# A decoder layer on eight cores: an input stage reordered, weights loaded at other times, a tile's transposes put one tile on

## The diff under test

In `gmlp`, `ssq_mm` is issued ahead of the step's projection instead of behind it. `elem` becomes a generator with three parts; between them the step now puts the scale of the norm (`sq_rstd`) and the pieces of `own_xn` or `prev_xn`, which stood behind the whole of `elem`. In step 0 the second tile's work is put behind `v_mm(0)`. The second, third and fourth weight units of the first group wait for certain pieces of x or of the gain to have landed, and the small constants are loaded after the first tile is normalised. In `o_stage` two weight units that have a place of their own (`WX`) are loaded in the third chunk instead of ahead of the first, the gain `GFF` in the first chunk instead of behind the last, and the reads of `oscr` stand ahead of those of x. In `front`, `h2` is cut into the normalisation (`h2x`) and the transposes (`h2t`): a tile's quarters 0 and 1 are transposed behind the next tile's second chunk, and quarters 2 and 3 behind the first chunk of the tile after that.

```diff
+    def const_loads():              # the six loads of constants, called in gmlp behind own_xn(0, q)
-    def gelu2(dst, ps_ap, ps_r):
+    def gelu2a(ps_ap, ps_r):        # Square, DVE product; returns tmp
+    def gelu2b(tmp, dst, ps_ap, ps_r):   # Tanh, DVE product
...
-            tmp = gelu2(gv, PS[b][:, :], ("ps", b))
+            tmp = gelu2a(PS[b][:, :], ("ps", b))
+            yield
+            gelu2b(tmp, gv, PS[b][:, :], ("ps", b))
+            yield
...
-        units["v"] = [ring_load(w_v[i], r=[xq.r] if i == 0 else ()) for i in range(4)]
+        gates = [A(XT[0].r[1] + 12288, 1024), A(GAIN.r[1] + 12288, 1024), A(XT[1].r[1] + 4096, 1024), A(XT[1].r[1] + 4096, 1024)]
+        units["v"] = [ring_load(w_v[i], r=[gates[i].r]) for i in range(4)]
         own_sq(0)
-        own_xn(0)
+        sq_rstd(0)
+        for q in range(4):
+            own_xn(0, q)
+        const_loads()
         own_tps(0)
-        own_sq(1)
-        own_xn(1)
...
-            if s < 7:
+            if 0 < s < 7:
                 own_tps(s + 1)
             if 11 <= s < 43:
                 prev_tp(s - 11)
+            for q in sqs:
+                ssq_mm(*q)
             if r < 8:
...
                 proj(3 + h, units["u"], HT2, R2, h)
-            for q in sqs:
-                ssq_mm(*q)
+            if s == 0:
+                own_sq(1)
+                sq_rstd(1)
+                for q in range(4):
+                    own_xn(1, q)
+                own_tps(1)
+                own_sq(2)
             for m in mixes:
                 mix_elem(*m)
-            if s > 0:
-                elem(s - 1)
+            ph = elem(s - 1) if s > 0 else iter(())
+            next(ph, None)
+            if s < 6:
+                sq_rstd((s + 2) % 2)
+                own_xn(s + 2, 0)
+                own_xn(s + 2, 1)
+            if 10 <= s < 42:
+                if s % 4 == 2:
+                    sq_rstd((s - 10) // 4 % 2)
+                prev_xn(s - 10)
+            next(ph, None)
+            if s < 6:
+                own_xn(s + 2, 2)
+                own_xn(s + 2, 3)
+            next(ph, None)
             for m in pend_mix:
                 mix_mm(m[0], m[1])
...
-            if s < 6:
-                own_xn(s + 2)
-            if 10 <= s < 42:
-                prev_xn(s - 10)
...
@@ o_stage
-        for i in range(2):
-            S.op("pool", ... dma_start(out=WX[i].ap, in_=w_o[28 + i]) ...)
...
+            if c == 2:
+                for i in range(2):
+                    S.op("pool", ... dma_start(out=WX[i].ap, in_=w_o[28 + i]) ...)
...
                 gpm_load(1)
+                dma_in(GFF, gff_d, "gff")
...
-        dma_in(GFF, gff_d, "gff")
+        for tg in range(2):
+            for q in range(3):
+                o_load(tg, q)
         for t in range(4):
             x_piece(t)
-        o_loads(0)
-        o_loads(1)
@@ ffn, front
+                cc(t, 6)
+                if t > 1:
+                    h2t(t - 2, 2)
+                    h2t(t - 2, 3)
+                cc_ev(t, 6)
+                if t:
+                    h2x(t - 1, 0)
+                    h2x(t - 1, 1)
+                cc(t, 7)
+                if t:
+                    h2t(t - 1, 0)
+                    h2t(t - 1, 1)
+                    h2x(t - 1, 2)
+                    h2x(t - 1, 3)
+                cc_ev(t, 7)
+                x1(t)
```

More of the change, by code:

```diff
@@ L347, in build_program @@
     xload(x_own, 1, 1)
[L348 to L353, removed]
+    def const_loads():
+        cload(TRI.ap, tri_d, TRI.r)
+        cload(WST.ap.rearrange("p (h t) -> p h t", t=128), wsT_d, WST.r, "wst")
+        cload(BSP.ap[0:16, :], bsp_d, BSP.r, "bsp")
+        cload(BSP.ap[32:48, :], bsp_d, BSP.r, "bsp2")
+        cload(pv.ap, pv_d, pv.r, "pv")
+        cload(flag.ap[:, 0:1], flag_d, flag.r, "flag")
     for c, v in ((C_EPS, EPS), (C_EPS4, 4 * EPS), (C_ONE, 1.0), (C_Q, 0.25)):
@@ L410, in gelu2 @@
         stt(tmp.ap, tmp.ap, C1, ps_ap, ALU.add, ALU.mult, [tmp.r, ps_r], [tmp.r])
+        return tmp
+    def gelu2b(tmp, dst, ps_ap, ps_r):
         act(tmp.ap, tmp.ap, AF.Tanh, [tmp.r], [tmp.r])
         stt(dst.ap, tmp.ap, 1.0, ps_ap, ALU.add, ALU.mult, [tmp.r, ps_r], [dst.r])
-        return tmp
     def proj(bank, unit, ht, base, half):
@@ L483, in own_sq, with own_xn @@
                 sq_piece(t % 2, q, t % 2)
[L484 to L492, removed]
+        def own_xn(t, q):
+            xn_piece(t % 2, q, t % 2, XN4[q])
+            if t + 2 < 8:
+                xpiece(x_own, t + 2, t % 2, q)
+            else:
+                xpiece(x_prev, t - 6, t % 2, q)
         def own_tps(t):
@@ L508, in prev_sq @@
             sq_piece(i % 2, q, i % 2)
-            if q == 3:
-                sq_rstd(i % 2)
         def prev_tp(idx):
@@ L590, in elem @@
             if r < 8:
-                v_elem(hg, r)
+                yield from v_elem(hg, r)
                 if r == 7 and hg < 3:
@@ L596, in elem @@
                 gu = (GU_L if hg == 3 else GU)[h]
-                gelu2(gu, PS[3 + h][:, :], ("ps", 3 + h))
+                tmp = gelu2a(PS[3 + h][:, :], ("ps", 3 + h))
+                yield
+                gelu2b(tmp, gu, PS[3 + h][:, :], ("ps", 3 + h))
+                yield
                 pend_mix.append((hg * 4 + j, h, gu))
-        xq = A(XT[0].r[1] + 12288, 1024)
-        units["v"] = [ring_load(w_v[i], r=[xq.r] if i == 0 else ()) for i in range(4)]
+        gates = [A(XT[0].r[1] + 12288, 1024), A(GAIN.r[1] + 12288, 1024), A(XT[1].r[1] + 4096, 1024), A(XT[1].r[1] + 4096, 1024)]
+        units["v"] = [ring_load(w_v[i], r=[gates[i].r]) for i in range(4)]
         own_sq(0)
-        own_xn(0)
+        sq_rstd(0)
+        for q in range(4):
+            own_xn(0, q)
+        const_loads()
         own_tps(0)
-        own_sq(1)
-        own_xn(1)
         to_elem = []
@@ L636, in gmlp @@
             pend_mix.clear()
-            if s == 0:
-                own_sq(2)
-            if s < 6:
-                own_xn(s + 2)
-            if 10 <= s < 42:
-                prev_xn(s - 10)
             if s < 5:
@@ L790, in rglru @@
         for k in range(NSTEP):
+            if k < 3:
+                for q in pend_ssq:
+                    ssq_mm(*q)
+                pend_ssq.clear()
             pe0(k)
             if k < 3:
-                sqs = list(pend_ssq)
-                pend_ssq.clear()
                 mixes = list(to_elem)
                 to_elem.clear()
-                for q in sqs:
-                    ssq_mm(*q)
                 for m in mixes:
@@ L801, in rglru @@
                 if k == 0:
-                    g_elem(63)
+                    for _ in g_elem(63):
+                        pass
                 for m in pend_mix:
@@ L852, in o_stage @@
         pe1, a2, d2, a3 = rg
-        for i in range(2):
-            S.op("pool", lambda e, i=i: e.dma_start(out=WX[i].ap, in_=w_o[28 + i]), w=[WX[i].r], dma=("wx", i))
         def omm(u, i, tg, bank, first, last):
@@ L888, in o_stage @@
             us = [ring_load(w_o[c * 4 + i]) for i in range(4)]
+            if c == 2:
+                for i in range(2):
+                    S.op("pool", lambda e, i=i: e.dma_start(out=WX[i].ap, in_=w_o[28 + i]), w=[WX[i].r], dma=("wx", i))
             if c == 0:
@@ L940, in o_stage, with o_load @@
                 gpm_load(c + 2)
[L942 to L946, removed]
+        def o_load(tg, q):
+            p = OP[tg % 2 * 4 + q]
+            dma_in(p, oscr[tg * 128:(tg + 1) * 128, q * 1024:(q + 1) * 1024], ("opl", tg % 2, q),
+                   [("oscr", tg, c) for c in (2 * q, 2 * q + 1)])
         def cc(tg, c):
@@ L981, in x1, with h2x @@
             rstd_small(stc(c + 5), stc(c + 4), 1.0 / D, C_EPS, [("x1r", par)], [("x1r", par)])
-        def h2(tg, q):
+        def h2x(tg, q):
             par = tg % 2
-            c = 240 + par * 8
             op = OP[par * 4 + q]
@@ L988, in h2, with h2t @@
             xn = XNB[q % 2]
-            stt(xn.ap, op.ap, stc(c + 5), g.ap, ALU.mult, ALU.mult, [op.r, ("x1r", par), g.r], [xn.r])
-            tps(xn, 6 + q % 2)
+            stt(xn.ap, op.ap, stc(240 + par * 8 + 5), g.ap, ALU.mult, ALU.mult, [op.r, ("x1r", par), g.r], [xn.r])
+            if q < 3 and tg + 2 < 8:
+                o_load(tg + 2, q)
+        def h2t(tg, q):
+            tps(XNB[q % 2], 6 + q % 2)
             d = gflat(R1, tg, q)
             pcopy("act", d.ap, d.r, 6 + q % 2)
-            if q == 3 and tg + 2 < 8:
-                o_loads(tg + 2)
-        dma_in(GFF, gff_d, "gff")
         us7 = [[ring_load(w_o[24 + i]) for i in range(4)], list(WX) + [ring_load(w_o[30 + i]) for i in range(2)]]
+        for tg in range(2):
+            for q in range(3):
+                o_load(tg, q)
         for t in range(4):
             x_piece(t)
-        o_loads(0)
-        o_loads(1)
-        return cc, cc_ev, x1, h2
+        return cc, cc_ev, x1, h2x, h2t
     def x_piece(idx):
@@ L1031, in ffn @@
     def ffn(o):
-        cc, cc_ev, x1, h2 = o
```

(18 more changed lines are left out.)

## The computation

```python
h = rmsnorm(x, pre_mix_g)
u, v, gate, xr = split(einsum('bsd,de->bse', h, w_in))     # 4 x 2048 columns
y_a = gelu(u) * (W_s @ rmsnorm(gelu(v)) + b_s)             # causal, chunks of 128 positions, 16 heads
y_b = rglru(conv(xr)) * gelu(gate)                         # a scan along the sequence
y = einsum('bse,ed->bsd', concat(rmsnorm(y_a), rmsnorm(y_b)), w_out)
x = x + rmsnorm(y, post_mix_g)
h = rmsnorm(x, pre_ffn_g)
x = x + rmsnorm(einsum('bsf,fd->bsd', silu(h @ w_g) * (h @ w_up), w_ffn_out), post_ffn_g)
```

## Where the time went without the edit

| | us |
|---|---|
| median of 3 runs | 5701.7 (5698.17 to 5707.57) |
| profiled execution, its time | 5738.78 |
| its span (slowest core, core 7) | 5737.0 |
| shortest core of it (core 3) | 5666.6 |
| PE busy in the span | 5383.6 (94%) |
| DVE, ACT, POOL busy | 1211.6, 1191.6, 288.6 |

### One profiled run, no edit

One profiled execution on the slowest core, in us unless ns is written; L12 is line 12 of the kernel. 1 busy time (PEld: TensorE's weight loads), 2 busy tenths in 40 slices (PEclk: granted clock), 3 DMA queues, 4 the chain that ended last, 5 costly groups with the idle time before them and its releaser, 6 DMA issues.

```text
span 5737.0 us, 63322 instructions; the slowest of 8 cores (5666.6 to 5737.0 us)
## 1 busy us (share of the span) xinstructions
PE 5383.6 (94%) x24804; PEld 2430.1 (42%) x24804; DVE 1211.6 (21%) x1852; ACT 1191.6 (21%) x1842; POOL 288.6 (5%) x444
## 2 busy tenths in 40 slices
PE   4877899999899779999999999999999999999997
PEld 2333334444344334444444444444444444444443
DVE  4332225565512341111000000000110000011106
ACT  4343227777611340000000000000000000000003
POOL 0000000000000000000000000000000000000006
PEclk9787799999999889999999999999999999999999
DMA  6552543232375665767555644444784444377849
GB/s 184 119 119 64 115 85 61 54 65 51 72 155 127 176 164 120 161 156 162 128 121 116 130 79 76 75 79 96 170 180 91 80 74 76 72 156 169 166 105 321
DMA packets 204599, 684.39 MB, mean 119 GB/s; under 512 B 51952, under 2 KB 52368, under 8 KB 165520
## 3 DMA queue, kind: packets, MB, share of 16 engines
q0 software_dynamic: 54144, 372.27, 37.9%
q1 hardware_dynamic: 150160, 308.08, 16.8%
HBM read 935.33 MB, written 117.18 MB: 183 GB/s over the span
## 4 chain that ended last, share of the span: by engine, by line
PE 87%; DMA 4%; DVE 3%; ACT 3%; issue 2%; SPq 1%; DVEq 0%; another core or an unknown queue 0%; ACTq 0%; POOL 0%; POOLq 0%
PE ps L421 56%; PE ps L1157 20%; PE ps L862 7%; PE ps L534 3%; DVE SB L300 3%; ACT SB L297 2%; DMA SB<-x_own 1%; DMA oscr<-SB 1%; DMA SB<-yscr 1%; PE ps L439 1%; DMA out<-SB 1%; DMA yscr<-SB 1%; ACT SB L977 0%; SPq L294 0%; DMA SB<-out 0%
## 5 line engine op out<-in xcount | busy, mean ns | idle before, releaser
L421 PE MATMUL ps<-SB 128*128 128x512 bf16 x15104 | 3336.3, 384 | 26.0 <-DVE SB L300 26.0
L421 PEld LDWEIGHTS ps<-SB 128*128 128x128 bf16 x15104 | 1488.7, 99 | 1845.5 <-issue 161.2
L1157 PE MATMUL ps<-SB 128*128 128x512 bf16 x5504 | 1189.4, 379 | 8.2 <-DVE SB L303 8.2
L297 ACT ACTIVATE SB<-ps 128x512 f32<-128x512 f32 (+1 forms) x468 | 305.6, 660 | 3482.1 <-PE ps L421 2960.5
L1157 PEld LDWEIGHTS ps<-SB 128*128 128x128 bf16 x5504 | 538.2, 98 | 658.7 <-issue 10.5
L303 DVE TENSOR_TENSOR SB<-SB,ps 128x512 bf16<-128x512 f32 x172 | 118.3, 688 | 2556.6 <-PE ps L421 2552.2
L300 DVE SCALAR_TENSOR_TENSOR SB<-SB 128x512 f32<-128x512 f32 (+2 forms) x576 | 510.7, 903 | 345.3 <-ACT SB L297 253.2
L862 PE MATMUL ps<-SB 128*128 128x512 bf16 x2048 | 464.0, 390 | 30.3 <-DMA SB<-w_o 16.1
L297 ACT ACTIVATE SB<-SB 128x512 f32<-128x512 f32 (+1 forms) x448 | 309.8, 705 | 339.4 <-PE ps L430 208.0
L862 PEld LDWEIGHTS ps<-SB 128*128 128x128 bf16 x2048 | 204.1, 100 | 283.7 <-issue 57.3
L439 PE MATMUL ps<-SB 128*128 128x128 bf16 x768 | 78.9, 268 | 260.4 <-DVE SB L300 235.1
(11 more groups left out here) (64 smaller groups left out, 748.0 us busy)
## 6 DMA issues: line engine op xcount, KB each, us to landing
SB<-w_fi POOLq DMA_DIRECT2D x172, 1024.0 KB, 8.2
SB<-w_fm POOLq DMA_DIRECT2D x48, 1024.0 KB, 13.8
fscr<-SB SPq DMA_DIRECT2D x192, 256.0 KB, 9.5
SB<-w_fo POOLq DMA_DIRECT2D x48, 896.0 KB, 10.8
SB<-w_fo POOLq DMA_DIRECT2D x48, 768.0 KB, 6.3
SB<-x_own SPq DMA_DIRECT2D x64, 512.0 KB, 6.1
SB<-w_o POOLq DMA_DIRECT2D x32, 1024.0 KB, 9.1
SB<-fscr SPq DMA_DIRECT2D x128, 256.0 KB, 11.8
```

Source lines behind the costliest of these rows:

```text
L297: S.op("act", lambda e: e.activation(out=out, in_=in_, func=func, **kw), r=r, w=w)
L421: ins = e.matmul(PS[bank][:, :].rearrange("p (t n) -> p t n", n=128), lhsT=v[:, kc, :], rhs=ht[:, 4 * half:4 * half + 4, kc, :], start=(kc ...
L1157: ins = e.matmul(PS[bank][:, :], lhsT=abs_[k].ap[:, tg * 128:(tg + 1) * 128], rhs=v[:, k, :], start=(first and k == 0), stop=(last and k = ...
```

## Expected

Bound: ACT and DVE begin a step's work only after the covering projection, plus slow clock. Terms -159 - 33 - 57 = -249 on core 7, -284 without the 0.81 stretch; -267 taken: 5701.7 to 5435 us, range 5370 to 5530.

## On the chip

Run time went down by 4.4%.

The change takes the kernel from 5704.1 to about 5455 us: a ratio of 0.956 with an interval of 0.955 to 0.958, and in a second series 0.958 (0.957 to 0.960). That is 249 us less in the first series and 239 in the second, where the kernel before took 5693 us; 267 and 5435 us were forecast, with a range of 5370 to 5530.

A forecast was written before the change was run, and what follows sets the result against it.

The forecast's parts named there:

- Steps 7 to 63: First stage, ssq_mm ahead and gelu in parts: PE becomes the bound; 450 us at full clock, 535 on core 7.
- the 12 us allowed: Steps 7 to 63: allowance for weight units or hscr writes that come late, bounds nothing and 40 us.
- rival A: u steps: hscr's store, a late unit or ACT's list takes over from ysq; 83 us not won, 5518; chance 0.14.
- The first steps: Start of the first stage: first v_mm ends at 59 not 73, v_mm(7) begins near 146; -20 us, bounds -5 and -33.
- WX: Output stage's start: later WX loads free the ring loads and end POOL's 116.3 us wait; -33 us, bounds 0 and -38.
- front: Stretch before the dense projections: 227 us become 170 with a period of 20.5; -57 us, bounds -20 and -85.
- rival C: front: gains little, since DVE and ACT hold the period near 26; 5495 us; chance 0.06.
- B: First stage: the 0.81 clock covers it on the slowest core also in the runs; 5519 us; chance 0.13.
- D: rglru and all behind it: clock stays at 0.81 past the first stage on one core; slower, 6175 us; chance 0.03.

The follow-up runs named there:

- the move alone: Kernel before with only ssq_mm put ahead of the projection, also in rglru's first three steps: 0.977, 132 us less.
- the three orders of front: Changed kernel with three projections ahead of the last tile's transposes: 0.956; plus sixth chunk's evacuation ahead of copies, x ahead of second tile's reads: 0.954; plus fourth-quarter x1 in x's buffer: 0.953.
- the fourth quarter apart: Changed kernel with x1 of a tile's fourth quarter written to x's buffer, not over the row being stored: 0.957, no gain.
- the projections first: Changed kernel with three more projections of the first four tiles ahead of the last tile's transposes: 0.956, 12 us less.
- the kernel without the move: Changed kernel with ssq_mm put back behind the projection, all else kept: 0.976, 5564 us.

## Review

### Why the prediction was right, and where its sizes were off

*What bounds the kernel.* Right. `ssq_mm` behind the projection, with one `ysq`, tied ACT to the projection: taking away the wait by order gives 132 us, by a second buffer 129. That no edit can win from 900 us on goes too far: the two seams behind 1300 us in the table gave 28 and 36 on core 7.

*Steps 7 to 63.* Right in size: 450 us were forecast at a clock of 1.00, and core 3 took 455.5 (610.09 - 154.6). The piece came after 5.3 us and not 5.6, the chain after 5.9 and not 6.2. In place of the 12 us allowed stands one wait of 8.04 us and one of 1.35 behind it, while ACT waits 9.2 us for the store of hscr: rival A, once and not in 24 steps. The forecast did not say what the gelu parts are worth by themselves, and it looked for trouble at `sq_rstd`; without the parts, four of the five longest waits of the stage (4.6 to 4.8 us on core 3, with the move alone) stand at v steps that end a half.

*The first steps.* Direction right, -20 mis-sized: 10 to 14. The first v_mm ended at 62.4 and not 59, for the two units that are let out behind half of the second x tile (12.85 and 3.40 us), and a step took 13.9 us (145.07 - 75.73, over five) and not 13.5.

*WX.* -33 was forecast and 26 measured alone (28 on core 7 and 16 on core 3 in the whole). POOL's wait and the wait for w_o went as said; not 5 but 10.7 us of the 34.7 are still lost, for the last `pe1`'s chain (1.28, 0.60 and 4.24 us) and slow matmuls behind it, not for y.

*front.* The term that was most mis-sized: -57 forecast, 37 alone and 31 to 36 in the whole. The forecast also set 170 us against 227 counted from 1930.4, as if that were the end of the first tile's two chunks. The 1520 matmuls from the third weight unit to there (core 7 before) are six chunks of 256 less the 112 done ahead of them, and three pieces of 32, so the second tile's first piece is already in them:

```profile
1601.75 319.59 PE L862 MATMUL ps<-SB 128*128 128x512 bf16 x1480 [0.63 <-ACT SB L306]
1921.64 8.79 PE L862 MATMUL ps<-SB 128*128 128x512 bf16 x40 [0.30 <-DMA SB<-w_o]
```

Like for like, as in the table, 170 against 233.9 would have been -64. Measured on core 7 are 13.9 for the second tile's chunks, 11.5 of waiting, 128.9 for six periods and 44.0 for the last tile, 198.3 us, where the forecast had 14, nothing, 123 and 33. The period was right (20.2 us in the rows above against 20.5), so rival C, a period near 26, did not come; its 5495 also does not follow from the prediction's own bound for that period, -20, which makes 5472. Two other parts were not right. The first wait is still 11.54 us: the edit also moves x's pieces behind six reads in SP's queue, which the prediction did not count, and x1 waits 10.02 us for x. With x ahead of three of the reads (the three orders of front) that wait of DVE's is 5.31 us on core 7. And the last two tiles wait 10.27 and 15.37 us, where one wait of 8 was allowed. In 1785 to 1850 us DMA is what x1 of both tiles waits for (share by slice, then issues with KB and median us to landing):

```profile
DMA  0029786799999999997999999999998999960000
...
SB<-w_fi POOLq DMA_DIRECT2D x6, 1024.0 KB, 25.7
SB<-x_own SPq DMA_DIRECT2D x4, 512.0 KB, 29.2
SB<-oscr SPq DMA_DIRECT2D x3, 512.0 KB, 4.7
```

Six weight units go out between 1794 and 1808 us, and a piece of x that takes 6.1 us over the whole kernel takes 29.2; the three reads of oscr, issued from 1788 us on, just ahead of the units, took 4.7. The Trainium skill ("DMA: Bandwidth & Descriptors", section on queues, rings and completion order) says that each DMA engine takes packets from the queues that have work for it in turn. These rows fit that: the transfers of one queue are late while another's fill the engines. That taking one store out of the tile's chain can't help there by itself, while work that doesn't need the tile does, is what the fourth quarter apart and the projections first show.

*The clock and the sum.* In the rows above neither B nor D came: 1.00 in both stretches. On core 3, at 1.00 in its dense steps before and after, the terms make 284 and measured 228: 56 too much, of which front is 26, the transition 17, the start 10 and the steps 5. The forecast of -267 missed the first series by 18 only (the second by 28), for two reasons. It had taken 17 off for a clock of 0.81 that it supposed in part of the runs before. In the profile before, cores 0, 1, 6 and 7 have it (0.76 to 0.79 from 160 to 400 us, where core 3 has 0.91, and a mean of 0.961 to 0.962 against 0.977); the first series did not record the clocks of its runs, but in the three later series no core of the kernel before has a mean below 0.970, so there the 17 us had no ground. And the time is that of the slowest core: in those series the cores of the kernel before lie 19 to 42 us apart, and those of the changed kernel 12 to 23, so the slowest wins some 10 us more than the shortest in the last series (237 against 228 in the mean), and 21 more than core 3 in the first. The near hit is in part two errors against each other, which is luck.

### What to carry to other kernels

An engine's list in program order can tie its whole work to another engine's long instruction through one small buffer; look at which instruction ends the wait, and whether order or a second buffer is cheaper (here they are worth nearly the same). Price each edit also by the DMAs that it moves past others, and at the seam of two stages look at what the next stage's loads do to the last tile's. Where a wait comes from full DMA, cover it with work that doesn't need the tile; here, taking one transfer out of the chain first only moved the wait, and won something, if anything, once the wait behind it was covered.

### What the runs showed of the hardware

A short wait can cost twice. In the kernel without the move, behind a wait of 2.91 us, a projection's 32 matmuls took 8.75 us; in the changed kernel, without one, 7.08. From 196 to 276 us the granted clock is 0.89 in the one (core 3) and 1.00 in the other:

```profile
196.00:276.00 80.00, 58.25 (x280) 0.89 0.51 111
```

```profile
196.00:276.00 80.00, 80.00 (x441) 1.00 0.66 150
```

So some 1.7 us of such a step of 13.2 is not the wait itself but the slower matmuls behind it. Not every wait of that length does this: in the kernel with the move alone, on core 3, 32 matmuls behind a wait of 2.46 us (until 313.55) took 7.07 us, and behind one of 2.06 (until 202.81) 8.61. What decides it no run here separates.
